# Second and third layer norms in two column parts, with the last two feed-forward groups projected down together

### What does this kernel compute?

```python
h = layer_norm(ALPHA * x + mix, ln1_g, ln1_b)
h = layer_norm(ALPHA * h + cross_attn(h, mk, mv, w_q, w_o), ln2_g, ln2_b)
f, new_conv = conv_ffn(h, conv_buf, w_gate, w_up, conv_w, conv_b, w_down)
y = layer_norm(ALPHA * h + f, ln3_g, ln3_b)

def layer_norm(x, g, b):
    mu = mean(x, -1); var = mean((x - mu) ** 2, -1)
    return (x - mu) * rsqrt(var + LN_EPS) * g + b

def cross_attn(h, k, v, w_q, w_o):
    q = h @ w_q
    p = softmax(q k^T * XHEAD_DIM ** -0.5)
    return (p v) @ w_o

def conv_ffn(h, buf, w_gate, w_up, conv_w, conv_b, w_down):
    gc = causal_conv_width_3(h @ w_gate) + conv_b
    return (silu(gc) * (h @ w_up)) @ w_down
```

### What does the change do?

The columns of the second and the third norm are handled in two parts: blocks 0 and 1 (728 columns) and block 2 (362). TensorE makes all 16 chunks of w_o for the first part, then for the second; the sums of the first part are taken after two chunks of the second. DVE alternates two chunks of normalization of the first part with the residual additions of two chunks of the second, and sums squares one chunk later than before. All eight blocks of w_o stay resident, four of them in BT's space. The first three outputs of the feed-forward (gate 0, up 0, gate 1) are made as normalized chunks arrive, and the rescaling of RT by ALPHA and the gain moves into the first group's convolutions. The last two groups are projected down in one, 16 matmuls deep, by parts like w_o; half of their weights lie in AT's space. The result is stored by parts. The staging buffers of v begin 18,496 bytes into BT's space, and the wait for their stores moves from chunk 0 to chunk 8 of q.

The diff is cut to its core. `square`, `means`, `gains`, `square_sum`, `chunk_sum` and `ln_sums` take the part `p` and work on its columns; `deviations` is the first half of the old `layer_norm`; `first_few` is the old `first_two` by parts. For f = 0, ACT copies the first block of up before the last block of gate.

```diff
...
+
+PARTS = (((0, 3),), ((0, 2), (2, 3)), ((0, 2), (2, 3)))
...
+    WBT = [sb("wbt%d" % i, [128, WS_SLOT // 2], BF16, OFF_BT + i * WS_SLOT) for i in range(4)]
+    WAT = [sb("wat%d" % i, [128, WS_SLOT // 2], BF16, OFF_AT + i * WS_SLOT) for i in range(4)]
...
-        STG["kv"[i // 8], i % 8] = sb("STG%d" % i, [128, 2, 256], F32, OFF_AT + 2048 * i if i < 8 else OFF_BT + 2048 * (i - 8))
+        STG["kv"[i // 8], i % 8] = sb("STG%d" % i, [128, 2, 256], F32, OFF_AT + 2048 * i if i < 8 else OFF_BT + 18496 + 2048 * (i - 8))
...
+    def plan_parts(i, grid):
+
+        for p, (b0, b1) in enumerate(PARTS[i]):
+            for mo in range(16):
+                for b in range(b0, b1):
+                    grid[mo][b] = tiles.new()
+                if p == 1 and mo == 1:
+                    plan_ln(i, 0)
+        plan_ln(i, 1)
+
...
+    t_g[0], t_up[0], t_g[1] = [None] * 3, [None] * 3, [None] * 3
+    FIRST = ((t_g[0], "g", 0), (t_up[0], "u", 0), (t_g[1], "g", 1))
+    for b0, b1 in PARTS[1]:
+        for grid, kind, f in FIRST:
+            for b in range(b0, b1):
+                grid[b] = tiles.new(drains=2 if kind == "g" and b == 2 else 1)
+    t_up[1] = [tiles.new() for _ in BLOCKS]
...
-    plan_ln(2)
+    plan_gu(range(F0[NGRP - 1], FC))
+    t_last = [[None] * 3 for _ in range(16)]
+    plan_parts(2, t_last)
...
+        elif ring == "bt":
+            buf = WBT[i - 4]
+        elif ring == "last":
+            buf = (WS[i // 2] if i < 8 else WAT[i // 2 - 4])[:, 2048 * (i % 2):2048 * (i % 2) + 2048]
...
+    for b in range(4, 8):
+        last_in["bt%d" % b] = t_s[NA - 1]
...
-        plan_load("main", j, ("wo", b), KC, 256, t_wo[2 * b + 1][2]); j += 1
+        if b < 4:
+            plan_load("main", j, ("wo", b), KC, 256, t_wo[2 * b + 1][2]); j += 1
+        else:
+            plan_load("bt", b, ("wo", b), KC, 256, t_wo[2 * b + 1][2])
...
+    for nb in range(8):
+        for k in range(2):
+            n = (6, 4, 0, 2, 8, 10, 12, 14)[nb] + k
+            last_in["l%d" % n] = last_in["3" + "ab"[k]] if n >= 6 and n < 8 else last_in[n // 2] if n < 6 else t_up[FC - 1][2]
+            plan_load("last", n, ("d", NGRP - 2 + k, nb), 8, 256, t_last[2 * nb + 1][2])
...
-        def linear(kind, kcw, nout, src, grid, per=2, first=0):
...
-                    for t, (c0, c1) in zip(grid[mo], BLOCKS):
+                    for t, (c0, c1) in list(zip(grid[mo], BLOCKS))[blocks[0]:blocks[1]]:
...
-        linear("wo", KC, 16, OT, t_wo)
-        ln_sums(1)
+        linear("wo", KC, 16, OT, t_wo, blocks=PARTS[1][0])
+        linear("wo", KC, 2, OT, t_wo, blocks=PARTS[1][1])
+        ln_sums(1, 0)
+        linear("wo", KC, 16, OT, t_wo, first=2, blocks=PARTS[1][1])
+        ln_sums(1, 1)
...
-        first_two([(w_view["g", 0][:, :, 0:128], t_g[0]), (w_view["u", 0][:, :, 0:128], t_up[0])], 1)
+        first_chunks = [(w_view[kind, 0][:, :, 128 * f:128 * f + 128], grid) for grid, kind, f in FIRST]
+        first_few(first_chunks, 1, 0)
+        first_few(first_chunks, 1, 1)
...
             for f in range(max(F0[gi], 1), F0[gi + 1]):
-                for kind, grid in (("g", t_g[f]), ("u", t_up[f])):
+                for kind, grid in (("g", t_g[f]), ("u", t_up[f]))[1 if f == 1 else 0:]:
...
+        def down_last(mos, p):
+
+            blocks = slice(*PARTS[2][p])
+            for mo in mos:
+                for t in t_last[mo][blocks]:
+                    pe.wait_ge(*free(t))
+            for k in range(2):
+                gi = NGRP - 2 + k
+                pe.wait_ge(*sig.at("act_g", F0[gi + 1] - 1))
+                for mo in mos:
+                    W = w_view["d", gi, mo // 2]
+                    pe.wait_ge(*w_ready(("d", gi, mo // 2)))
+                    for fl in range(8):
+                        for t, (c0, c1) in zip(t_last[mo][blocks], BLOCKS[blocks]):
+                            ins = pe.matmul(out=bank(t)[:, 0:c1 - c0], lhsT=W[:, fl, (mo % 2) * 128:(mo % 2) * 128 + 128],
+                                            rhs=ACTG[gi % 2][:, fl, c0:c1], start=(k == 0 and fl == 0), stop=(k == 1 and fl == 7))
+                            if k == 1 and fl == 7:
+                                ins.then_inc(*fill(t))
+
         gate_up(0)
-        for gi in range(NGRP):
-            if gi + 1 < NGRP:
-                gate_up(gi + 1)
+        for gi in range(NGRP - 2):
+            gate_up(gi + 1)
             down(gi)
-        ln_sums(2)
+        gate_up(NGRP - 1)
+        down_last((0, 1, 2), 0)
+        for mo in range(3, 16):
+            down_last((mo,), 0)
+        for mo in range(2):
+            down_last((mo,), 1)
+        ln_sums(2, 0)
+        for mo in range(2, 16):
+            down_last((mo,), 1)
+        ln_sums(2, 1)
...
         def layer_norm(i, grid):
             for mo in range(16):
-                square(i, grid, mo)
-            means(i)
+                square(i, 0, grid, mo)
+            square(i, 1, grid, 0)
+            square(i, 1, grid, 1)
+            means(i, 0)
             for kc in range(KC):
-                gains(i, kc)
+                gains(i, 0, kc)
+                if kc + 2 < 16:
+                    square(i, 1, grid, kc + 2)
+            means(i, 1)
+            for kc in range(KC):
...
-        act.wait_ge(*sig.at("st_rest", ("v", 7)))
         for mo in range(16):
+            if mo == 8:
+                act.wait_ge(*sig.at("st_rest", ("v", 7)))
             for t, (c0, c1) in zip(t_q[mo], BLOCKS):
                 act.wait_ge(*full(t))
                 act.activation(out=QT[:, mo, c0:c1], in_=bank(t)[:, 0:c1 - c0], func=AF.Copy, scale=SCALE).then_inc(*drain(t))
...
+        def residual(i, p, grid, mo):
+            if i == 0 and mo % 4 == 0:
+                dve.wait_ge(*sig.at("xr%d" % (mo // 4), 0))
+            if mo == 15:
+                square_sum(i, p, 14)
+            for b in range(*PARTS[i][p]):
+                t, (c0, c1) = grid[mo][b], BLOCKS[b]
+                dve.wait_ge(*full(t))
+                x = RT[:, mo, c0:c1]
+                if i == 0:
+                    dve.scalar_tensor_tensor(out=x, in0=x, scalar=ALPHA, in1=bank(t)[:, 0:c1 - c0], op0=ALU.mult,
+                                             op1=ALU.add).then_inc(*drain(t))
+                else:
+                    dve.wait_ge(*(sig.at("ln_scaled", (0, mo)) if i == 1 else drained(t_dn[NGRP - 3, mo][2])))
+                    tt(x, x, bank(t)[:, 0:c1 - c0], ALU.add).then_inc(*drain(t))
+            if mo == 15:
+                square_sum(i, p, 15)
+            elif mo:
+                square_sum(i, p, mo - 1)
+
...
-                dve.wait_ge(*sig.at("ln_std", (i, b)))
-                dve.reciprocal(out=LNT[1][:, c0:c1], in_=LNT[2][:, c0:c1]).then_inc(*sig.up("ln_rstd", (i, b)))
-            normalize(dve, "v", i, list(range(KC)))
-            if i < 2:
-                dve.wait_ge(*sig.at("gba", 0))
-                for kc in range(KC):
-                    dve.wait_ge(*sig.at("ln_out", (i, kc)))
-                    dve.tensor_scalar(out=RT[:, kc, :], in0=RT[:, kc, :], scalar1=GBA[i][:, 0, kc:kc + 1], scalar2=GBA[i][:, 1, kc:kc + 1],
-                                      op0=ALU.mult, op1=ALU.add).then_inc(*sig.up("ln_scaled", (i, kc)))
-
-        residual(0, t_out)
-        layer_norm(0)
...
+        def normalize(i, p, kcs):
+
+            c0, c1 = cols(i, p)
+            for kc in kcs:
+                x = RT[:, kc, c0:c1]
+                tt(x, x, LNT[0][:, c0:c1], ALU.subtract).then_inc(*sig.up("ln_mid", (i, p, kc)))
+            for kc in kcs:
+                x = RT[:, kc, c0:c1]
+                dve.wait_ge(*sig.at("ln_mid", (i, p, kc)))
+                tt(x, x, LNT[1][:, c0:c1], ALU.mult).then_inc(*sig.up("ln_norm", (i, p, kc)))
+
+        def rescale(i, kcs):
+
+            dve.wait_ge(*sig.at("gba", 0))
+            for kc in kcs:
+                dve.wait_ge(*sig.at("ln_out", (i, len(PARTS[i]) - 1, kc)))
+                dve.tensor_scalar(out=RT[:, kc, :], in0=RT[:, kc, :], scalar1=GBA[i][:, 0, kc:kc + 1], scalar2=GBA[i][:, 1, kc:kc + 1],
+                                  op0=ALU.mult, op1=ALU.add).then_inc(*sig.up("ln_scaled", (i, kc)))
+
+        def layer_norm(i, grid):
+
+            for mo in range(16):
+                residual(i, 0, grid, mo)
+            residual(i, 1, grid, 0)
+            residual(i, 1, grid, 1)
+            deviations(i, 0)
+            for k in range(0, KC, 2):
+                normalize(i, 0, (k, k + 1))
+                if k + 2 < 16:
+                    residual(i, 1, grid, k + 2)
+                    residual(i, 1, grid, k + 3)
+            deviations(i, 1)
+            for k in range(0, KC, 2):
+                normalize(i, 1, (k, k + 1))
+
+        for mo in range(16):
+            residual(0, 0, t_out, mo)
+        deviations(0, 0)
+        for k in range(0, KC, 2):
+            normalize(0, 0, (k, k + 1))
+        rescale(0, range(KC))
...
                 if gi >= 2 and f == F0[gi]:
                     dve.wait_ge(*full(t_dn[gi - 2, 15][2]))
```

(165 more changed lines are left out.)

47 lines of the change are left out of this document (18 added, 29 removed).

### What did one profiled run look like?

The page is one execution under the profiler, slowest core; times in us unless marked ns, Lnnn a source line. Parts: engine busy times, 40 slices in busy tenths (PEclk is TensorE's granted clock), DMA queues, the critical chain, the costliest instruction groups (busy, mean ns, idle before and its releaser), DMA issues.

```text
span 2406.1 us, 36054 instructions; the slowest of 8 cores (2384.4 to 2406.1 us)
## 1 busy us (share of the span) xinstructions
PE 1913.1 (80%) x12844; PEld 1159.5 (48%) x12844; DVE 1120.7 (47%) x2266; ACT 599.6 (25%) x1259; POOL 345.4 (14%) x379
## 2 busy tenths in 40 slices
PE   4988511799977976445994999899999999999970
PEld 1443300456654643223651665566665665666640
DVE  4953688623382034332449334434333333334468
ACT  1121410421142133222114333132132032032024
POOL 1122633113310000111330000000000000000150
PEclk9999865799998987555996999999999999999995
DMA  8712100487795312999502442443333343442423
GB/s 137 112 29 45 45 1 9 100 184 131 134 152 99 71 36 45 170 169 173 90 13 41 71 71 49 64 73 68 67 71 70 71 71 69 73 71 59 71 42 149
DMA packets 55310, 196.13 MB, mean 82 GB/s; under 512 B 6432, under 2 KB 11424, under 8 KB 53600
## 3 DMA queue, kind: packets, MB, share of 16 engines
q0 software_dynamic: 44608, 165.64, 41.1%
q1 hardware_dynamic: 10528, 28.18, 3.5%
HBM read 343.81 MB, written 15.49 MB: 149 GB/s over the span
## 4 chain that ended last, share of the span: by engine, by line
PE 64%; DMA 12%; DVE 11%; issue 8%; ACT 3%; POOL 1%; DVEq 0%; ACTq 0%; POOLq 0%; SPq 0%
PE psb L729 27%; PE psb L609 16%; PE psb L745 10%; PE psb L449 4%; DMA ws<-kTs 3%; DVE TS L1004 3%; PE psb L628 2%; DMA WIS<-w_in_s 2%; DMA ws<-vs 2%; DMA ws<-w_down 2%; DMA p_mem_v<-STG 1%; DVE RT L1004 1%; PE psb L484 1%; PE psb L485 1%; DVE RT L1323 1%
## 5 line engine op out<-in xcount | busy, mean ns | idle before, releaser
L729 PE MATMUL psb<-AT,ws 128*128 128x364 bf16 (+1 forms) x4128 | 645.2, 318 | 9.9 <-DVE GS L1269 9.9
L729 PEld LDWEIGHTS psb<-AT,ws 128*128 128x128 bf16 x4128 | 402.3, 97 | 252.1 <-issue 11.1
L745 PE MATMUL psb<-ACTG,ws 128*128 128x364 bf16 (+1 forms) x2112 | 340.7, 322 | 31.5 <-DVE RT L1004 23.3
L745 PEld LDWEIGHTS psb<-ACTG,ws 128*128 128x128 bf16 x2112 | 207.0, 99 | 164.4 <-issue 43.8
L1004 DVE TENSOR_TENSOR RT<-RT,psb 128x364 f32<-128x364 f32 x336 | 158.5, 528 | 207.2 <-PE psb L745 157.0
L609 PE MATMUL psb<-AT,ws 128*128 128x364 bf16 (+1 forms) x1440 | 228.5, 321 | 16.4 <-ACT BTt L933 14.2
L609 PEld LDWEIGHTS psb<-AT,ws 128*128 128x128 bf16 x1440 | 141.5, 98 | 103.1 <-issue 19.4
L1274 DVE CAST UE<-psb 128x364 bf16<-128x364 f32 x88 | 43.1, 531 | 254.9 <-PE psb L729 254.9
L1254 DVE SCALAR_TENSOR_TENSOR CA<-GE,CW,CA 128x128 f32<-128x128 f32 (+3 forms) x264 | 135.9, 570 | 53.6 <-ACT CA L982 48.7
L881 ACT ACTIVATE LNT<-RT 128x1090 f32<-128x1090 f32 x48 | 53.4, 1113 | 340.2 <-DVE RT L1004 224.0
L1235 DVE TENSOR_REDUCE SM<-psb 4x1 f32<-4x256 f32 (+2 forms) x100 | 41.3, 413 | 181.9 <-PE psb L686 181.4
(11 more groups left out here) (246 smaller groups left out, 2354.8 us busy)
## 6 DMA issues: line engine op xcount, KB each, us to landing
ws<-w_gate POOLq DMA_DIRECT2D x22, 1024.0 KB, 8.5
ws<-w_up POOLq DMA_DIRECT2D x22, 1024.0 KB, 8.9
ws<-w_down POOLq DMA_DIRECT2D x40, 512.0 KB, 5.4
ws<-kTs POOLq DMA_DIRECT2D x16, 1024.0 KB, 16.3
ws<-vs POOLq DMA_DIRECT2D x16, 1024.0 KB, 13.5
RT<-xr SPq DMA_DIRECT2D x4, 2180.0 KB, 22.7
yT<-RT SPq DMA_DIRECT2D x8, 1090.0 KB, 4.6
ws<-w_out POOLq DMA_DIRECT2D x8, 1024.0 KB, 11.7
```

Source lines behind the costliest of these rows:

```text
L729: ins = pe.matmul(out=bank(t)[:, 0:c1 - c0], lhsT=W[:, kc, (f % 2) * 128:(f % 2) * 128 + 128], rhs=AT[:, kc, c0:c1], start=(kc == 0), stop ...
L745: ins = pe.matmul(out=bank(t)[:, 0:c1 - c0], lhsT=W[:, fl, (mo % 2) * 128:(mo % 2) * 128 + 128], rhs=ACTG[gi % 2][:, fl, c0:c1], start=(fl ...
```

### How long did it take before?

| | |
|---|---|
| time, median of 3 runs | 2411.23 us (2409.47 to 2412.05) |
| the profiled execution | 2407.6 us; span of its slowest core 2406.1 us |
| spans of the eight cores | 2384.4 to 2406.1 us |
| busy: PE / DVE / ACT / POOL | 80% / 47% / 25% / 14% of the span |
| PE busy, by 40 slices of 60 us | `4988511799977976445994999899999999999970` |
| granted clock of PE, by slices, in tenths | `9999865799998987555996999999999999999995` |
| chain that ended last | PE 64%, DMA 12%, DVE 11%, issue 8% |
| bytes moved by DMA | 196.13 MB |

### What happened to the run time?

Run time went down by 2.5%.

| | before | after |
|---|---|---|
| time, median of 4 runs | 2410.35 us | 2351.56 us |
| ratio to before, 95% interval | | 0.9753 (0.9733 to 0.9772) |
| span of the slowest core, profiled execution | 2406.1 us | 2349.7 us |
| PE busy / DVE busy, share of the span | 80% / 47% | 81% / 46% |

The change takes 2.5% off.

A forecast was written before the change was run, and what follows sets the result against it. TensorE was taken to bound the kernel in its projections, the vector engine around the layer norms. Gains of 14, about 20 and 26 us sum to 60, giving 2351 us, 8 in 10 between 2336 and 2376.

The forecast's parts named there:

- the three places: Copies of q behind the v stores, second norm, third norm: forecast gains of 14, about 20 and 26 us.
- First term: Copies of q: TensorE's 14.2 us wait for the v stores goes once the store buffers move; gain 14 us.
- Second term: Second norm: last third of w_o, 40 us of TensorE, runs under the first part's normalization; gain about 20 us.
- The chain on VectorE: Second norm: first part summed at 1229, normalized by 1275, deviations 7, second normalization 16, third blocks 10: 1308 us.
- Third term: Third norm: merged down projection runs without idle time, then the same chain by parts; end 2380 against 2406, gain 26 us.
- the merged projection is no longer held by the sums of squares: Last down projections: merged, they stop waiting for sums of squares; last matmul would come at 2328 us.
- The 16 us of idle time: Third norm: TensorE's idle time between 2279 and 2345 us, 16 us, was to go.
- The rest of the chain: Third norm after the last matmuls: 2305, 2351, 2358, 2374, then 6 us of last gains and stores: 2380 us.
- The small additions beside GpSimd: Risk: small additions may run slower beside GpSimd; with longer waits of part sums, this would eat 5 to 20 us.
- The way to slower: Feed-forward: granted TensorE clock falls by 8% through some 900 us, giving 2423 us; chance of slower 0.03.

### Why was the prediction right in its sum and off in its terms?

The time was forecast at 2351 us and came to 2351.56. That it came so close is in part luck. Forecast were 14 + 20 + 26 = 60 us; on the slowest cores of the two profiles the three places gave 13.5, 14.1 and 29.1, so the second was 6 us too large and the third 3 too small.

**What makes the kernel faster.** The third norm. From the last gate or up matmul to the end the cores take 170.1 us (median) instead of 201.5, which is 31.4 us where the kernel's time fell by 58.8. Two things share it. Splitting the norm by columns brings 14.2: with it in one part again the stretch takes 184.3 us and the kernel 2359.4 (2405.8 for the old kernel beside it). Adding up each chunk's squares one chunk later brings 12.8: in the old kernel with this one reordering the stretch takes 188.7 us, and the kernel 2395.7 against 2409.8. The remaining 4.4 us are left for the merged projection and what else differs between those two kernels; no run takes that alone. The next gain is 15.5 us around the second norm, mostly from rescaling RT later, and then 11.9 (13.5 on the slowest core) from v's staging buffers.

**First term, q and the stores of v: forecast 14, right on the slow cores.** The forecast took TensorE's 14.2 us behind ScalarE's copies of q as saved in full once the staging buffers lie elsewhere. On the slowest core of each profile the stage shrank from 87.5 to 73.9 us, and on the median core from 85.7 to 73.8. With the buffers put back in the changed kernel the wait returned, 5.9 to 14.7 us by core, and the median stage was 82.0.

**Second term, the second norm: forecast 20, and here the step failed.** The chain on VectorE was sized well: interleaving was given 46 us and took 47.5, the second part's normalization 16 and took 14, and gate 1 was done at 1293.1 us where the forecast, less its own first term, had 1294. But the forecast let TensorE go on at once. It had counted that nine starting tiles share six banks, and not who drains them: up 1 needs the two banks of gate 1's first blocks, which ScalarE copied only after all of chunk 0's convolution. TensorE stood 9.1 us. With those two copies made earlier, 1.6 us were left there and 3.4 appeared ahead of gate 2. Measured from the end of attention to the last gate or up matmul, the gain is 15.5 us (1072.5 to 1057.0), and 14.1 on the slowest cores.

The forecast also gave these 20 us to the parts, and named the moved rescaling without a gain of its own. In the old kernel VectorE rescaled RT for 12.2 us before it drained gate 0's last bank, and TensorE stood 9.9 us for that. With the second norm in one part and the rescaling moved, this wait was 1.1 us, the stretch took 1060.0 us and the kernel 2349.6: 12.5 of the 15.5 us are there without the parts. With the parts kept and the rescaling put back, it took 1056.9 and the kernel 2347.0. Either measure brings most of the gain without the other. With the parts the rescaling falls into idle time of VectorE, and the 9.1 us for gate 1's banks take the place of the old wait.

**Third term, the third norm: forecast 26, measured 29 on the slowest cores and 31 on the median.** The step "the merged projection is no longer held by the sums of squares" came true, as TensorE was busy for 121.4 of the 123 us of these projections, but it gave the credit to the merging. TensorE was held because VectorE waited for ScalarE's square before each sum, and the change also moved the sums one chunk back. The old 8-deep projections with this order alone run dense: 121.5 us from the last up to the last down matmul instead of 132.7. Whether merging alone would do the same stays open. The 16 us of idle time that the step was to recover, between 2279 and 2345 us, were misread too: the old kernel's last down matmul ended at 2338.7 us, and only 9.9 of the 16.2 us lay before it. The forecast's own times took back 10 (2338 to 2328), so the sum was not hurt. The rest of the chain was sized a little long: the forecast had 174 us from the last up matmul to the end, and the slowest core took 171.3. The small additions beside GpSimd, a risk that the forecast named, took 0.52 us each as before.

**The way to slower** that the forecast named was a granted clock 8% lower in the feed-forward, as TensorE pauses less. It did not come. From 1500 to 2160 us the trace has 1.00, the 2.4 GHz level, on all eight cores at once, each busy for 648 to 655 of 660 us. The Trainium skill, in "TensorE: Matmul & The Clock Gate", section "Seeing it yourself", tells to budget 1.95 GHz for dense matmuls on all cores; by that rule the feed-forward would have been slower before and after alike, and this trace does not agree with it, with 1.00 in those 660 us.

### What carries over to other kernels?

When an engine alternates with another over chunks (add, have it squared, sum), first take the result one chunk later; here a few moved lines alone brought about 14 us, where a large restructuring brought 59. Before work is overlapped by parts, list for the first tiles behind it which engine drains each bank and what that engine does first; the gain ends at the earliest undrained bank. And where a change has several measures on one chain, undo each by itself: here two of them were worth 12.5 and 15.5 us each by itself, and 15.5 together.

### What did the runs show of the hardware?

VectorE's addition of two float32 tiles of 1,090 columns in SBUF took 2.08 us in the mean where GpSimd summed chunks in the same stretch (the sums of squares). Operations of the same shapes took 1.29 us where GpSimd did nothing (the normalization). Two groups of the kernel before, from 2279 us on, with shape, count, busy us and mean ns:

```profile
L1004 DVE TENSOR_TENSOR LNT<-LNT,LNT 128x1090 f32<-128x1090 f32 x15 | 31.2, 2080 | 21.8 <-ACT LNT L881 21.8
...
L1320 DVE TENSOR_TENSOR RT<-RT,LNT 128x1090 f32<-128x1090 f32 x16 | 19.9, 1286 | 0.1
```

The Trainium skill, in "SBUF — State Buffer", section "Who interferes with whom", says that a VectorE instruction with two SBUF inputs contends with a GpSimd instruction that reads SBUF. The trace agrees, 2.08 against 1.29 us. The mean hides who gives way, which two neighbouring pairs show:

```profile
2290.76 1.30 DVE L1004 TENSOR_TENSOR LNT<-LNT,LNT 128x1090 f32<-128x1090 f32 x1 [1.43 <-ACT LNT L881]
2291.27 3.15 POOL L1381 TENSOR_TENSOR LNT<-LNT,RT 128x1090 f32<-128x1090 f32 x1
2294.57 2.11 POOL L1381 TENSOR_TENSOR LNT<-LNT,RT 128x1090 f32<-128x1090 f32 x1
2294.82 3.01 DVE L1004 TENSOR_TENSOR LNT<-LNT,LNT 128x1090 f32<-128x1090 f32 x1 [1.43 <-ACT LNT L881]
```

In both, the one that started first kept its shortest time and the other took over 3 us. In the changed kernel with the third norm in one part VectorE's sums took 1.39 us in the mean and GpSimd's 3.11. The additions that take one input from PSUM stayed at 0.52 us per block of 364 columns in the same stretch.

TensorE's clock follows its pauses: 0.57 in the 21 us in which it was busy for 2.9 (1241 to 1262 us, changed kernel), between its levels of 1.2 and 2.4 GHz, and still 0.81 in the 9 us of the third blocks, where 48 matmuls took 9.2 us instead of 7.5. So the pauses before it cost 1.7 us there beyond their idle time.

How long the stores of v hold up q differs by core in one execution: 6.4 to 14.9 us in the kernel before. The slowest cores are among those that wait longest, and they set the time.
